# A fused Hymba-style block on eight cores: the attention's first scores, bias and exponentials placed in the projection's last fill

## The edit

Some of pair 0's opening moves from `attention` into `in_projection`, into the last gate panel's fill. A new class `Opening` holds what both blocks use (`x[0]`, `E[0]`, `sums`, `most`, `neg_most`), in SBUF that the unused end of `early_hi` had.

- `score(0)` and `score(1)` stand in the middle of the last fill, after its first 12 matmuls. They go to the banks of `pT` and to `pF`'s banks 2 and 3.
- `turn_values(0, 0)` stands behind the last fill, into `pG`.
- `add_bias(0)` stands on VectorE ahead of the last panel's `empty`; `exps(0)` is ScalarE's last step in the block.
- Pair 0's rounding stands one gate panel sooner on ScalarE; on VectorE one panel sooner are `clear_queries`, `lower_queries` and the first `lower_keys`, while the second `lower_keys` stays after panel `N_O` + 2.
- The PSUM banks of `attention` and `rest_of_block` are dealt out in another order, so that what the opening wrote lies where `attention` reads it; in `rest_of_block` the fills' index is moved by `FIRST` = 2.

```diff
@@ in_projection
+        first_banks = [pT[:, n].rearrange("p c t -> p (c t)") for n in range(2)], [pF[:, FILLS - 1], pX]
+        first_scores = pT[:].rearrange("p s c t -> p s (c t)")[:, :, 0:KEYS // 2]
+        opening.values_bank = pG[:].rearrange("p (c t) -> p c t", t=P)
+        opening.second_bank = pF[:, FILLS - 1:FILLS + 1]
...
                 for k in range(KD):
+                    if n == OUT - 1 and k == KD // 2:
+                        open_attention()
...
+            def open_attention():
+
+                pe.wait_ge(W_done, H * TILES)
+                opening.score(pe, 1, first_banks[0])
+                pe.wait_ge(emptied, FIRST_FILL[OUT - 1])
+                pe.wait_ge(rooted, H)
+                opening.score(pe, 2, first_banks[1])
...
+            pe.wait_ge(hid_done, H)
+            opening.turn_values(pe, opening.values_bank, ident)
@@ ScalarE
-                if n == N_O + 1:
+                if n == N_O:
                     pairs.round_keys(act, 0, 0)
                     pairs.round_queries(act, 0)
                     pairs.round_keys(act, 0, 1)
+            opening.exps(act)
@@ VectorE
-                    if n == N_O + 2:
+                    if n == N_O + 1:
                         pairs.clear_queries(nc.vector, 0)
                         pairs.lower_queries(dve, nc.vector, 0)
                         pairs.lower_keys(dve, nc.vector, 0, 0)
+                    if n == N_O + 2:
                         pairs.lower_keys(dve, nc.vector, 0, 1)
+                        opening.add_bias(dve, first_scores)
@@ class Opening
+    def score(self, pe, p, banks):
+
+        pairs, size = self.pairs, KEYS // 2
+        pe.wait_ge(pairs.k_split, 1)
+        pe.wait_ge(pairs.q_split, 1)
...
+    def add_bias(self, dve, scores):
+
+        both = lambda row: row.rearrange("p (b n) -> p b n", b=2)
+        self.nc.vector.memset(self.sums, 1.0)
+        dve.wait_ge(self.pairs.bias_loaded[0], 16)
+        dve.wait_ge(self.scored, 1)
...
@@ attention
-        pS = [a.ps(f"pS{s}", [P, 2, BANK]) for s in range(2)]
-        pT = a.ps("pT", [P, 2, BANK // P, P])
+        pS = [a.ps("pS0", [P, 2, BANK]), second_scores]
...
-            score(0)
-            score(1)
-            turn_values(0, 0)
...
-                exps(n)
+                if n:
+                    exps(n)
...
-            nc.vector.memset(sums[:], 1.0)
             pairs.clear_queries(nc.vector, 1)
-            add_bias(0)
             values_out(0, 0)
@@ rest_of_block
-    FREE = 6
+    FREE, FIRST = 6, 2
...
-                return begun[:, f] if f < BEGUN else pF[:, f % FREE]
+                return begun[:, f] if f < BEGUN else pF[:, (f + FIRST) % FREE]
```

More of the change, by code:

```diff
@@ L213, in fill_at, with in_projection @@
     return FIRST_FILL[n] + i
-def in_projection(nc, ring, consts, mixed, last_gate, pairs, early, early_hi, x_lo_room, v_room, z_room, xT, columns, w_in, zA, ident, ones, eps):
+def in_projection(nc, ring, consts, mixed, last_gate, pairs, opening, early, early_hi, x_lo_room, v_room, z_room, xT, columns, w_in, zA, ident, ones, eps):
     H, W1 = M_HEADS, M_DIM + 1
@@ L1516, in lower_queries, with __init__, take, turn_values @@
         ops.tensor_tensor(self.halo_places(q_lo), raw[:, :, 0:HALO], f32(self.halo_places(q_hi)), ALU.subtract).then_inc(self.q_split, 1)
-def attention(nc, ring, pairs, mixed, last_gate, gating, mix_hi, mix_lo, xT, h1, h1_loaded, ident):
+class Opening:
+    PAIRS, TURNS = A_HEADS // 2, 2 * (OWN // P) + 1
+    V_FIRST = 4
+    def __init__(self, nc, pools, pairs, room):
+        self.nc, self.pairs = nc, pairs
+        self.room, self.at = room[:, pairs.PARTS:], 0
+        self.x, self.E = self.take(KEYS), self.take(KEYS)
+        self.sums = self.take(2 * self.TURNS).rearrange("p (s n) -> p s n", s=2)
+        self.most, self.neg_most = self.take(3), self.take(3)
+        self.scored, self.reduced, self.biased, self.exped, self.x_turned = pools.sems("scored reduced biased exped x_turned")
+    def take(self, n):
+        self.at += n
+        return self.room[:, self.at - n:self.at]
+    def score(self, pe, p, banks):
+        pairs, size = self.pairs, KEYS // 2
+        pe.wait_ge(pairs.k_split, 1)
+        pe.wait_ge(pairs.q_split, 1)
+        queries = slice(pairs.HALOS + (p - 1) * P, pairs.HALOS + p * P)
+        for b in range(2):
+            first = CHUNK + (p - 1) * P + b * size
+            keys = pairs.k2[0][:, 0, first:first + size]
+            self.nc.tensor.matmul(banks[b][:, 0:size], pairs.tiles_of(pairs.q_hi[0])[:, 0, queries], keys, start=True, stop=False)
+            last = self.nc.tensor.matmul(banks[b][:, 0:size], pairs.tiles_of(pairs.q_lo[0])[:, 0, queries], keys, start=False, stop=True)
+        last.then_inc(self.scored, 1)
+    def turn_values(self, pe, tiles, ident):
+        pe.wait_ge(self.pairs.v_loaded[0], 16)
+        for at in range(self.V_FIRST):
+            last = self.nc.tensor.transpose(tiles[:, at], self.pairs.vT[0][:, CHUNK + at * P:CHUNK + (at + 1) * P], ident[:])
+        last.then_inc(self.x_turned, 1)
+    def add_bias(self, dve, scores):
[3 more added lines that the diff above has]
+        dve.wait_ge(self.scored, 1)
+        self.nc.vector.tensor_tensor_reduce(both(self.x), scores, both(self.pairs.bias[0][:, 0, 0, :]), 1.0, 3 * NEG, ALU.add, ALU.max,
+                                            self.most[:, 0:1]).then_inc(self.reduced, 1)
+        dve.wait_ge(self.reduced, 1)
+        self.nc.vector.tensor_scalar(self.neg_most[:, 0:1], self.most[:, 0:1], -1.0, None, ALU.mult).then_inc(self.biased, 1)
+    def exps(self, act):
+        act.wait_ge(self.biased, 1)
+        self.nc.scalar.activation(self.E, self.x, ACT.Exp, bias=self.neg_most[:, 0:1], accum_out=self.sums[:, 0, 0:1]).then_inc(self.exped, 1)
@@ L1524, in attention @@
+def attention(nc, ring, pairs, opening, mixed, last_gate, gating, mix_hi, mix_lo, xT, h1, h1_loaded, ident):
     PAIRS, NB = A_HEADS // 2, KEYS // P
@@ L1539, in attention @@
         halo_bias = a.sb("halo_bias", [HALOS, PAIRS, BAND + CHUNK])
[L1540 to L1541 removed]
+        x = [opening.x] + [a.sb(f"x{s}", [P, KEYS]) for s in (1, 2)]
+        E = [opening.E] + [a.sb(f"E{s}", [P, KEYS]) for s in (1, 2)]
         ET = [a.sb(f"ET{s}", [P, NB, P]) for s in range(3)]
[L1543 to L1545 removed]
+        most, neg_most, sums = opening.most, opening.neg_most, opening.sums
         rsum = a.sb("rsum", [P, TURNS])
         heads = a.sb("heads", [P, 2 * TILES, A_DIM])
+        pT = a.ps("pT", [P, 2, BANK // P, P])
+        second_scores = a.ps("pS1", [P, 2, BANK])
         with ExitStack() as first:
             pF = Pools(nc, first, "att").ps("begun", [P, BEGUN, BANK])
[L1550 to L1551 removed]
+        pS = [a.ps("pS0", [P, 2, BANK]), second_scores]
         pO = a.ps("pO", [P, 2 * TILES, A_DIM])
@@ L1789, in add_bias @@
                 added = bias[c % 2][:, e, p - 1, :] if p else halo_bias[:, c, :]
-                nc.vector.tensor_tensor_reduce(both(x[s][0:rows, 0:width]), pS[n % 2][0:rows, :, 0:width // 2], both(added),
+                scores = pS[n % 2] if n > 1 else opening.second_bank
+                nc.vector.tensor_tensor_reduce(both(x[s][0:rows, 0:width]), scores[0:rows, :, 0:width // 2], both(added),
                                                1.0, 3 * NEG, ALU.add, ALU.max, most[0:rows, s:s + 1]).then_inc(reduced, 1)
@@ L2300, in build_program @@
         early = base.sb("early", [P, KD * BANK])
-        early_hi = base.sb("early_hi", [P, KD * BANK], fp32r)
+        with ExitStack() as first:
+            early_hi = Pools(nc, first, "all").sb("early_hi", [P, KD * BANK], fp32r)
+        opening_room = base.sb("opening_room", [P, KD * BANK])
         z_room = base.sb("z_room", [P, M_HEADS * (PRE + BANK)])
```

28 lines of the change are left out of this document (15 added, 13 removed).

## The program it belongs to

```
a  = RMSNorm(x);  z = a @ W_in                     # columns: mLSTM q k v o i f, attention q k v
A  = mLSTM(conv+SiLU(q, k), v, i, f), 4 heads x 128, chunks of 64; head layer norm * sigmoid(o)
B  = softmax(q k^T * 64**-0.5 + bias[head, distance]) v, 8 heads x 64,
     each chunk of 64 frames reads itself and the 8 chunks before it
h  = x + concat(A, B) @ W_out
h  = h + (gelu(gate) * val) @ W_down,  gate, val = split(causal_conv3(RMSNorm(h) @ W_up))
h  = h + (p @ W_ple) * sigmoid(RMSNorm(h) @ W_gate)
y  = RMSNorm(h)
```

## Baseline

| | us |
|---|---|
| median of 3 runs | 666.14 (665.75 to 669.01) |
| the profiled execution, its own time | 666.04 |
| span of its slowest core (core 3), first to last instruction | 664.3 |
| spans of all cores | 661.6 to 664.3 |
| busy on core 3: TensorE / VectorE / ScalarE / GpSimd | 644.7 / 364.2 / 364.9 / 359.0 |
| the gate panels' fills, core 3 | 340.0 to 351.5 |
| first score of the attention, core 3 | 353.4 |
| first instruction of `rest_of_block` on TensorE, core 3 | 417.1 |

### Its profile

The page is one execution under the profiler, slowest core; times in us unless marked ns, Lnnn a source line. Parts: engine busy times, 40 slices in busy tenths (PEclk is TensorE's granted clock), DMA queues, the critical chain, the costliest instruction groups (busy, mean ns, idle before and its releaser), DMA issues. The chain is left out here.

```text
span 664.3 us, 12052 instructions; the slowest of 8 cores (661.6 to 664.3 us)
## 1 busy us (share of the span) xinstructions
PE 644.7 (97%) x4650; PEld 600.7 (90%) x4650; DVE 364.2 (55%) x755; ACT 364.9 (55%) x643; POOL 359.0 (54%) x304
## 2 busy tenths in 40 slices
PE   7999999999999999999998999999999999999995
PEld 6899799799889998898897888999999999999994
DVE  5566497573443582485516784465566555341364
ACT  5677476555426653242235674658766666545562
POOL 3842325005005494354133551679988889899960
PEclk9999999999999999999998999999999999999997
DMA  6661318100003474238587841665876666577721
GB/s 166 183 174 48 79 36 182 38 1 1 1 1 71 94 155 122 57 89 193 140 245 188 208 136 33 195 171 154 206 194 181 188 186 179 159 197 192 206 58 64
DMA packets 122385, 85.88 MB, mean 129 GB/s; under 512 B 3412, under 2 KB 113876, under 8 KB 121812
## 3 DMA queue, kind: packets, MB, share of 16 engines
q1 hardware_dynamic: 122040, 84.85, 49.6%
q10 hardware_dynamic: 288, 0.27, 0.1%
HBM read 80.12 MB, written 4.98 MB: 128 GB/s over the span
## 5 line engine op out<-in xcount | busy, mean ns | idle before, releaser
L157 POOL TENSOR_TENSOR w_lo<-w_raw,w_hi 128x512 fp32r<-128x512 f32 (+1 forms) x200 | 253.0, 1301 | 111.0 <-ACT w_hi L150 110.9
L150 ACT ACTIVATE w_hi<-w_raw 128x1024 fp32r<-128x1024 f32 (+1 forms) x100 | 103.5, 1036 | 61.9 <-PE inp_pF L79 33.3
L77 PE MATMUL rest_pF<-rest_x_hi,w_hi 128*128 128x258 f32 (+1 forms) x416 | 118.2, 284 | 1.7 <-DVE rest_x_lo L2129 0.7
L79 PE MATMUL rest_pF<-rest_x_hi,w_lo 128*128 128x258 f32 (+1 forms) x416 | 117.2, 282 | 0.0
L78 PE MATMUL rest_pF<-rest_x_lo,w_hi 128*128 128x258 f32 (+1 forms) x416 | 117.1, 282 | 0.0
L77 PEld LDWEIGHTS rest_pF<-rest_x_hi,w_hi 128*128 128x128 f32 x416 | 78.4, 188 | 2.7 <-DVE rest_x_lo L2129 1.1
L78 PEld LDWEIGHTS rest_pF<-rest_x_lo,w_hi 128*128 128x128 f32 x416 | 78.8, 189 | 0.1
L79 PEld LDWEIGHTS rest_pF<-rest_x_hi,w_lo 128*128 128x128 f32 x416 | 78.6, 189 | 0.0
L1347 POOL TENSOR_TENSOR all_mixed<-all_mixed,inp_square 128x512 f32<-128x512 f32 x16 | 23.7, 1480 | 86.3 <-ACT inp_square L730 85.1
L77 PE MATMUL rest_pF<-rest_act_hi,w_hi 128*128 128x256 f32 x176 | 48.6, 276 | 0.0
L78 PE MATMUL rest_pF<-rest_act_lo,w_hi 128*128 128x256 f32 x176 | 48.6, 276 | 0.0
(11 more groups left out here) (358 smaller groups left out, 1820.7 us busy)
## 6 DMA issues: line engine op xcount, KB each, us to landing
w_raw<-w_ffn_up SPq DMA_DIRECT2D x44, 512.0 KB, 5.0
w_raw<-w_in SPq DMA_DIRECT2D x20, 512.0 KB, 6.6
all_early<-xT SPq DMA_DIRECT2D x32, 256.0 KB, 5.7
w_raw<-w_ffn_down SPq DMA_DIRECT2D x16, 512.0 KB, 4.2
w_raw<-w_out SPq DMA_DIRECT2D x8, 512.0 KB, 9.4
w_raw<-w_ple_gate SPq DMA_DIRECT2D x8, 512.0 KB, 4.8
zA<-inp_stage SPq DMA_DIRECT2D x8, 416.0 KB, 3.7
w_raw<-w_ffn_down SPq DMA_DIRECT2D x8, 384.0 KB, 3.8
```

The costliest lines, as they stand in the source:

```text
L77: nc.tensor.matmul(out, w_hi(k), x_hi(k), start=start and k == 0, stop=False)
L79: last = nc.tensor.matmul(out, w_lo(k), x_hi(k), start=False, stop=stop and k == kt - 1)
L150: self.nc.scalar.activation(self.slot(0, n)[:, 0:kt, :], self.raw[:, n % RAW, 0:kt, :], ACT.Copy).then_inc(self.upper, 1)
L157: self.nc.gpsimd.tensor_tensor(self.slot(1, n)[:, ks, :], self.raw[:, n % RAW, ks, :], f32(self.slot(0, n)[:, ks, :]), ALU.subtract).then_ ...
```

## A guess before measuring

TensorE's standing or half-clock time was taken as the bound. On core 3 `turn(1)` comes 2.79 us sooner, less 0.1 for a possible half clock: 666.14 - 2.7 = 663.4 us, range (8 in 10) 662.0 to 665.6.

## On the chip

The edit hardly moved the run time (-0.32%).

| | before | after |
|---|---|---|
| median of 14 runs each, us | 665.96 | 664.06 |
| ratio of the undisturbed runs, 95% interval | | 0.9968 (0.9961 to 0.9975) |
| profiled execution, us / span of its slowest core | 666.04 / 664.3 | 664.47 / 662.7 |
| slowest core of the profiled execution | 3 | 7 |

The kernel is 0.32% faster, 2.1 us; the forecast was 2.7 us. Ratios and mean spans are of undisturbed executions only; in the experiments without `_short` or `_again` in their names the cores of one die ran slower in most executions, so where no ratio is given the reading rests on intervals within the profile, which this did not change.

The account below looks back on a forecast made before the run.

Parts of the forecast that it names:

- Splitting a panel sooner: Pair 0's split ahead of the last fill: first `lower_keys` ready 1.5 us before TensorE asks, cost nothing.
- Eight matmuls for 1.27 us: Score matmuls inside the last fill: 0.22 us for the first, 0.15 for each further one, lengthening the fill by 1.27.
- The exit 0.59 us later: Block's end: VectorE leaves at 353.51, 0.59 us later, since 0.68 of the insertion fills time in which VectorE was late.
- the half-clock price of 1.05 us: Behind the last fill: four value transposes take 1.05 us at half clock and end by 353.5 even so.
- First score to `turn(1)` in 3.50 us: Attention's opening: VectorE's back-to-back chain sets `turn(1)` at 357.49; core 7's 5.45 us becomes 3.50.
- The sum: Opening up to `turn(1)`: gains of 2.7 us on core 3, 1.4 on core 7, 1.7 on core 0.
- core 3 still the slowest: Whole kernel after the change: spans of 661.6, 661.1 and 660.2 us for cores 3, 7 and 0.
- only TensorE's time can be had: Whole kernel: the last-ending chain of waits is almost all TensorE's, so only its standing or half-clock time can be gained.
- The half-clock stretch: Rival, behind `turn(1)`: the slow clock moves onto work instead of going, costing 1.5 us; time 664.9, chance 0.20.
- The fill was not held: Rival, last fill: scores wait for VectorE's split; at 2.7 us more the gain is gone, 666.1, chance 0.05.
- The queries of pair 2: Rival, behind the opening: late load holds ScalarE, 3.9 us stand, 667.3, chance 0.05; otherwise hidden with 2.5 us slack.
- More than worked out: Rival, block change: half-clock stretch gone and change-over time hidden too, gain some 3.5 us, 662.6, chance 0.06.

Follow-up runs that it names:

- split_late: Changed kernel with pair 0's rounding and splitting put back where the kernel before has them; TensorE stood 1.23 us inside the last fill, ratio not tested.
- split_only: Kernel before with only pair 0's rounding and splitting moved one panel sooner; ratio to before 0.9981 (0.9971 to 0.9991), from its repeat.
- scores_only: Changed kernel with `add_bias(0)` and `exps(0)` put back at the attention's start; ratio to before 0.9994 (0.9978 to 1.0009).
- bias_two: Changed kernel with `add_bias(1)` moved into the projection as well; ratio to before 0.9984 (0.9963 to 1.0006), repeated 0.9960 (0.9948 to 0.9972).
- banks_only: Kernel before with only the change's order of PSUM tensors and `FIRST` = 2; ratio to before 0.9998 (0.9976 to 1.0021).
- after_again: Changed kernel unaltered, run again beside others on one chip; ratio to before 0.9969 (0.9958 to 0.9980), median 663.77 us.

## Looking back

### Why the prediction was right, and where it was off

*Direction, place and range.* The time fell by less than 0.5% and lies within the range. The exit and the opening are where the time came from.

*Splitting a panel sooner.* Costed at nothing on TensorE's side: right, the moved scores did not wait. On core 7 the first `lower_keys` ended at 349.81 and TensorE asked at 351.34, a cover of 1.53 us where 1.5 was worked out. `split_late` shows the price of being without it, 1.23 us of standing.

*Eight matmuls for 1.27 us.* They lengthened the distance between the last two `empty` from a fill's 2.83 to 4.01, so 1.18 us. The first of the group did not cost more than the others there: from 351.34 to 352.35 there are seven steps of 0.144.

*The exit 0.59 us later.* Measured 0.53: from the last-but-one `empty` to the first score 4.72 us before, 5.25 after. The reason given, that VectorE was late, is what `split_only` shows: there the exit comes 0.65 us sooner. One line of this part doesn't add up: at the half-clock price of 1.05 us the value transposes would have ended at 352.74 + 1.05 = 353.8, not by 353.5, and so behind VectorE. They took 0.60 us at full clock and ended 0.36 us ahead of it.

*First score to `turn(1)` in 3.50 us.* Measured 3.46 on all eight cores, and VectorE's copy is what ended the wait. `scores_only` and `bias_two` show the same chain from both sides: one `add_bias` more there costs 1.07 us in I, one less gains 0.56.

*The sum.* For one core it was right: 10.17 - 8.71 = 1.46 us where the clock had stayed up (1.4 forecast for core 7) and 11.60 - 8.71 = 2.89 where it had fallen at once (2.7 for core 3). The step that was off is "core 3 still the slowest": the sum of the one core on which the clock had fallen at once, and so had cost most, was taken for the kernel's. Which core ends last changes from run to run, and so does whether its clock fell. The mean of I over the cores fell by 2.25 us against the profile of before and by 1.76 against that of `banks_only`, which has the same opening; the kernel's 2.1 us lies between. The prediction's own 0.59 and 3.50, with the 4.72 us up to the first score, make an I of 8.81 us; set against the mean of 10.96 they would have forecast 2.15. The gain divides into 0.65 us for VectorE's late `lower_keys`, 0.81 for the steps moved ahead of the exit, and on average 0.3 to 0.8 for the clock; by the mean spans it is 0.63, 0.71 and 0.46.

*What bounds the kernel.* The shares in the earlier trace rows add up to 36% of the span, so they don't carry the sentence that only TensorE's time can be had. What carries it is that TensorE is busy for 97% of the span.

*The rivals.* The half-clock stretch did not move: none in the opening or behind it up to 652 us on any of the 16 cores seen with the change. In the last 12 us the clock falls on every core, before and after the change alike; TensorE mostly stands there. The rival was priced from a stretch of 3.1 us, but the window of the earlier trace rows cuts it short; it lasted 3.4 us, as shown below. The fill was not held. The queries of pair 2 landed in 6.2 to 6.5 us on core 7 and ScalarE took them without a wait. Once, on core 0 of `after_again`, ScalarE waited 1.47 us for pair 3's queries, 24 us behind `turn(1)`; that core's time from `turn(1)` to the end, 302.3 us, is the shortest of the eight all the same. More than worked out did not come either.

### What to carry to other kernels

Where all engines meet, look for the one that is late, and free it before moving work ahead of the meeting: here 1.2 us of matmuls went ahead of the exit and delayed it by 0.5, because VectorE had been 0.65 us late. What then counts is the chain of the engine that fills the empty pipeline behind it, not the busiest engine. And a kernel's time on many cores is that of whichever is slowest this time: work a sum out for every core, and don't take the one that the profile shows slowest for all of them. When the effect is small, compare the mean of the cores' spans as well: here it told 0.46 us from none where the slowest core's time could not.

### What the runs showed of the hardware

Whether the clock falls isn't decided by the length of the idle time alone. With 1.93 us of idle time on TensorE at the exit it fell on 6 of 8 cores in one profile and on 2 of 8 in another; with 2.06 us on 5 of 8; with 0.45 to 1.28 us at the exit on none of the 88 cores in eleven profiles, and on none of the eight of `split_late` for 1.23 us inside a fill. Nothing between 1.28 and 1.93 us was tried. Where it fell, on 13 cores in all, it stayed at 1.2 GHz for about 3.4 us. Core 3 before (columns as in the earlier trace rows):

```profile
353.00:357.00 4.00, 3.60 (x15) 3.59 (x16) 1.37 (x7) 2.29 (x4) 0.00 (x0) 0.57 0.29 72
```

4.00 x (1 - 0.57) / 0.5 is 3.4 us. It cost up to 1.43 us, core 3's 11.60 against 10.17, and as little as 0.30 on core 0 (10.47), where it fell later. The Trainium skill, TensorE: Matmul & The Clock Gate, section A second HAM failure mode: psum-queue depth-cycling, says that short idle times between groups of matmuls, if frequent enough, can make the clock swing between its levels; this is what the prediction puts under HAM oscillation. At single gaps of about 2 us the rows show such falls; at the 0.84 and 0.95 us of the changed opening they show none.
